# Sums of feed-forward weights made once by GpSimd and read back from device memory

## What was changed

The weight sums leave the up stages. During attention GpSimd takes 44 units (2 layers, 11 pairs, `w1` and `w3`). For each it loads the raw weights with conversion, makes the four sums with four operations of its own, and stores the seven operands in bfloat16 in an internal device tensor `wcs`. The conversion of `w2` is spread over the same loop, one piece a unit. In the up stages SyncE's queue loads the seven operands of each pair, all of them, from `wcs`. VectorE no longer makes weight sums; the token sums of a stage are split, T1 and T2 ahead of the first block sums and T3 and T4 behind them. Attention's epilogue steps are spread in smaller portions, the remaining side items are taken from pair 5 on in fives, and the loads of the residual are tied to steps. Buffers move in SBUF to make room. The core of the diff:

```diff
-        w13 = [view(o_, [128, 2, 8, 256], BF16) for o_ in (133, 189)]
-        wsum = [view(o_, [128, 3, 2, 512], BF16).rearrange("p s w (k c) -> p s w k c", k=4) for o_ in (141, 207)]
-        part = [[view(165 + 2 * i, [128, 512], F32) for i in range(3)], [view(o_, [128, 512], F32) for o_ in (173, 175, 213)]]
+        w7 = [[view(o_, [128, 7, 4, 128], BF16) for o_ in os_] for os_ in ((133, 140), (189, 207))]
...
-                        product("P1", w, W[w], True, w13[sl][:, w, 0:4, 0:128], B11)
+                        product("P1", w, W[w], True, w7[sl][w][:, A11_], B11)
                         Y[w] = free_bank("Y%d" % w, l, blk, p)
-                        product("P2", w, Y[w], True, w13[sl][:, w, 4:8, 0:128], B21)
+                        product("P2", w, Y[w], True, w7[sl][w][:, A12_], B21)
                     for w in range(2):
                         pe.wait_ge(*snap.at("1", w, l, blk, p))
-                        pe.wait_ge(*w_sum.at("S2", l, blk * NP + p))
                         pe.wait_ge(*t_sum.at(2, st))
-                        product("P6", w, W[w], False, wsum[sl][:, 1, w], T2)
+                        product("P6", w, W[w], False, w7[sl][w][:, S2_], T2)
                     for w in range(2):
                         Z[w] = free_bank("Z%d" % w, l, blk, p)
-                        product("P5", w, Z[w], True, wsum[sl][:, 0, w], T1)
+                        product("P5", w, Z[w], True, w7[sl][w][:, S1_], T1)
                         pe.wait_ge(*snap.at("2", w, l, blk, p))
-                        pe.wait_ge(*w_sum.at("S3", l, blk * NP + p))
                         pe.wait_ge(*t_sum.at(3, st))
-                        product("P7", w, W[w], False, w13[sl][:, w, 0:4, 128:256], T3)
+                        product("P7", w, W[w], False, w7[sl][w][:, S3_], T3)
                     for w in range(2):
                         pe.wait_ge(*snap.at("3", w, l, blk, p))
                         pe.wait_ge(*t_sum.at(4, st))
-                        product("P4", w, W[w], False, w13[sl][:, w, 4:8, 128:256], T4)
+                        product("P4", w, W[w], False, w7[sl][w][:, A22_], T4)
                         pe.wait_ge(*block_sum.at("22", w, l, blk, p))
-                        pe.wait_ge(*w_sum.at("S4", l, blk * NP + p))
-                        product("P3", w, Z[w], False, wsum[sl][:, 2, w], B22)
-                    for _ in range(3 if p >= 3 else 0):
+                        product("P3", w, Z[w], False, w7[sl][w][:, S4_], B22)
+                    for _ in range(5 if p >= 5 else 0):
...
-            def weight_sums(l, p):
-
-                raw_, s_ = w13[p % 2], wsum[p % 2]
-                A11, A21 = raw_[:, :, 0:4, 0:128], raw_[:, :, 0:4, 128:256]
-                A12, A22 = raw_[:, :, 4:8, 0:128], raw_[:, :, 4:8, 128:256]
-                for w in range(2):
-                    dve.wait_ge(*w13_in[p % 2][w].at(l, p))
-                V.tensor_tensor(out=s_[:, 0], in0=A21, in1=A22, op=ALU.add).then_inc(*w_sum.up("S1", l, p))
-                dve.wait_ge(*w_sum.now())
-                V.tensor_tensor(out=s_[:, 1], in0=s_[:, 0], in1=A11, op=ALU.subtract).then_inc(*w_sum.up("S2", l, p))
-                V.tensor_tensor(out=A21, in0=A11, in1=A21, op=ALU.subtract).then_inc(*w_sum.up("S3", l, p))
-                dve.wait_ge(*w_sum.at("S2", l, p))
-                V.tensor_tensor(out=s_[:, 2], in0=A12, in1=s_[:, 1], op=ALU.subtract).then_inc(*w_sum.up("S4", l, p))
...
                     steps(root, 3)
+                    steps(epi, 1)
                 else:
-                    steps(epi, 3)
-                if c == 251:
-                    weight_sums(0, 0)
...
-            def token_sums(st):
-
-                for t in range(8):
-                    dve.wait_ge(*emptied(("nt", st, t) if st else ("nt", t)))
-                V.tensor_tensor(out=T1, in0=B12, in1=B11, op=ALU.subtract).then_inc(*t_sum.up(1, st))
-                dve.wait_ge(*t_sum.now())
-                V.tensor_tensor(out=T2, in0=B22, in1=T1, op=ALU.subtract).then_inc(*t_sum.up(2, st))
-                V.tensor_tensor(out=T3, in0=B22, in1=B12, op=ALU.subtract).then_inc(*t_sum.up(3, st))
-                dve.wait_ge(*t_sum.at(2, st))
-                V.tensor_tensor(out=T4, in0=B21, in1=T2, op=ALU.subtract).then_inc(*t_sum.up(4, st))
+            def token_sums(st, first):
+
+                if first:
+                    for t in range(8):
+                        dve.wait_ge(*emptied(("nt", st, t) if st else ("nt", t)))
+                    V.tensor_tensor(out=T1, in0=B12, in1=B11, op=ALU.subtract).then_inc(*t_sum.up(1, st))
+                    dve.wait_ge(*t_sum.now())
+                    V.tensor_tensor(out=T2, in0=B22, in1=T1, op=ALU.subtract).then_inc(*t_sum.up(2, st))
+                else:
+                    V.tensor_tensor(out=T3, in0=B22, in1=B12, op=ALU.subtract).then_inc(*t_sum.up(3, st))
+                    dve.wait_ge(*t_sum.at(2, st))
+                    V.tensor_tensor(out=T4, in0=B21, in1=T2, op=ALU.subtract).then_inc(*t_sum.up(4, st))
...
+                    if p == 0:
+                        token_sums(4 * l + blk, True)
                     block("11", 0, 1, "Y", "P2")
                     block("11", 1, 1, "Y", "P2")
+                    if p == 0:
+                        token_sums(4 * l + blk, False)
                     gate_block("11", 1, 0, 0)
+                    if l == 0 and blk == 0 and p < 5:
+                        steps(epi, 3)
                     block("22", 0, 3, "Z", "P5")
                     block("22", 1, 3, "Z", "P5")
                     gate_block("22", 3, 1, 1)
-                    if q + 1 < 2 * NP:
-                        weight_sums(l, q + 1)
+                    if l == 0 and blk == 0 and p < 5:
+                        steps(epi, 3 if p < 4 else 100)
                     block("12", 0, 2, "Z", "P3")
                     dve.wait_ge(*grp.at("P4", 1, *at))
                     dve.wait_ge(*ev_act.at("W0", *at))
                     V.tensor_tensor(out=GT[2 * p + 1][:, 0:512], in0=bank(banks.of("W1", *at)), in1=sil21, op=ALU.mult).then_inc(*gated.up("21", *at))
                     block("12", 1, 2, "Z", "P3")
                     gate_block("12", 2, 0, 1)
-                    if l == 0 and blk == 0 and p < 3:
-                        steps(epi, 14)
-                    for _ in range(3 if p >= 3 else 0):
...
-
-            for l in range(2):
-                for j in range(NJ):
-                    nc.gpsimd.dma_start(out=w2s_d[l][:, :, j, :].rearrange("h p c -> p h c"), in_=w2_d[l][j * 128:(j + 1) * 128, :].rearrange("p (h c) -> p h c", h=2)).then_inc(*w2_cast[l].up16())
-
-            def load_w13(l, p):
-                cs = slice((p % NP) * 256, (p % NP + 1) * 256)
-                nc.gpsimd.dma_start(out=w13[p % 2][:, 0, :, :], in_=rows(w1_d[l][:, cs])).then_inc(*w13_in[p % 2][0].up16(l, p))
-                nc.gpsimd.dma_start(out=w13[p % 2][:, 1, :, :], in_=rows(w3_d[l][:, cs])).then_inc(*w13_in[p % 2][1].up16(l, p))
-
-            def ffn_loads(l):
-                for p in range(2, 2 * NP):
-                    pool.wait_ge(*grp.at("P3", 1, l, (p - 2) // NP, (p - 2) % NP))
-                    load_w13(l, p)
-
-            pool.wait_ge(*side.at("op0", 15, 2))
-            load_w13(0, 0)
-            load_w13(0, 1)
-            ffn_loads(0)
+            pool.wait_ge(*ev_dve.at("fold", 1))
+
+            def raw_load(u):
+
+                b, l, p = u % 2, u // (2 * NP), u // 2 % NP
+                if u >= 2:
+                    pool.wait_ge(*wraw_out[b].at(u - 2))
+                nc.gpsimd.dma_start(out=wraw[b], in_=rows((w1_d, w3_d)[u % 2][l][:, p * 256:(p + 1) * 256])).then_inc(*wraw_in[b].up16(u))
+
+            def raw_sums(u):
+
+                b, l, p, w = u % 2, u // (2 * NP), u // 2 % NP, u % 2
+                A11, A21 = wraw[b][:, 0:4, 0:128], wraw[b][:, 0:4, 128:256]
+                A12, A22 = wraw[b][:, 4:8, 0:128], wraw[b][:, 4:8, 128:256]
+                S1, S2, S4 = wsums[:, 0], wsums[:, 1], wsums[:, 2]
+                pool.wait_ge(*wraw_in[b].at(u))
+                if u >= 1:
+                    pool.wait_ge(*wsum_out.at(u - 1))
+                nc.gpsimd.tensor_tensor(out=S1, in0=A21, in1=A22, op=ALU.add).then_inc(*wsum_made.up("S1", u))
+                pool.wait_ge(*wsum_made.at("S1", u))
+                nc.gpsimd.tensor_tensor(out=S2, in0=S1, in1=A11, op=ALU.subtract).then_inc(*wsum_made.up("S2", u))
+                nc.gpsimd.tensor_tensor(out=A21, in0=A11, in1=A21, op=ALU.subtract).then_inc(*wsum_made.up("S3", u))
+                pool.wait_ge(*wsum_made.at("S2", u))
+                nc.gpsimd.tensor_tensor(out=S4, in0=A12, in1=S2, op=ALU.subtract).then_inc(*wsum_made.up("S4", u))
+                place = wcs_d[l][p, w].rearrange("q s (k c) -> q (s k) c", k=4)
+                nc.gpsimd.dma_start(out=place[:, 0:8, :], in_=wraw[b][:, :, 0:128]).then_inc(*wraw_out[b].up16(u))
+                pool.wait_ge(*wsum_made.at("S3", u))
```

(104 more changed lines are left out.)

15 lines of the change are left out of this document (removed).

## The program it belongs to

```python
def swiglu(h, w1, w3, w2):                 # D_MODEL 1024, D_FF 2816
    return (jax.nn.silu(h @ w1) * (h @ w3)) @ w2

def reference(...):
    h = x
    for i in range(DEPTH):                 # DEPTH 2
        hn = rms_norm(h, norm_mix_g[i])
        m = even_mixer(...) if i % 2 == 0 else odd_mixer(...)
        h = h + m
        hn = rms_norm(h, norm_ffn_g[i])
        h = h + swiglu(hn, ffn_w1[i], ffn_w3[i], ffn_w2[i])
    return rms_norm(h, final_norm_g)
```

## The kernel as it stood

| | |
|---|---|
| Time, median of 3 runs (range) | 1988.83 us (1986.59 to 1989.62) |
| The profiled execution's own time | 1988.78 us |
| Its span, slowest core (core 1) | 1987.7 us |
| Busy: TensorE, VectorE, ScalarE, GpSimd | 90%, 56%, 52%, 7% of the span |
| 130 to 815 us, attention: TensorE busy | 627.4 of 685 us |
| 815 to 985 us, first up stage: TensorE busy, granted clock | 137.8 of 170 us, 0.92 |
| 1070 to 1225 us, second up stage: TensorE busy, granted clock | 144.0 of 155 us, 0.99 |
| Up matmuls (L774), 2464 of them: busy, idle before them | 563.0 us, 64.8 us |
| Block sums of VectorE (L1521), 264: busy | 177.4 us |
| HBM read, written | 206.84 MB, 19.92 MB |

### Profiler output for the unedited kernel

The page is one execution under the profiler, slowest core; times in us unless marked ns, Lnnn a source line. Parts: engine busy times, 40 slices in busy tenths (PEclk is TensorE's granted clock), DMA queues, the critical chain, the costliest instruction groups (busy, mean ns, idle before and its releaser), DMA issues.

```text
span 1987.7 us, 35918 instructions; the slowest of 8 cores (1972.5 to 1987.7 us)
## 1 busy us (share of the span) xinstructions
PE 1798.9 (90%) x12527; PEld 971.5 (49%) x12527; DVE 1117.7 (56%) x2300; ACT 1036.6 (52%) x1479; POOL 131.7 (7%) x171
## 2 busy tenths in 40 slices
PE   5899999999969998878799998999998989999995
PEld 3675555666546665434344443444444434444442
DVE  4774545545536577765552775323557665266665
ACT  3555888888868887533420344146764442033421
POOL 0000000002110000010100110010010110011000
PEclk7999999999989999989999999999999999999997
DMA  9423220002999104054750464523033676046442
GB/s 232 134 70 65 82 55 24 7 1 57 162 186 153 36 19 66 10 62 57 122 112 1 58 82 52 111 57 61 12 43 82 84 85 112 1 50 81 62 154 85
DMA packets 147406, 148.33 MB, mean 75 GB/s; under 512 B 10400, under 2 KB 129440, under 8 KB 146464
## 3 DMA queue, kind: packets, MB, share of 16 engines
q0 software_dynamic: 118288, 69.22, 29.2%
q1 hardware_dynamic: 28800, 76.57, 12.7%
q10 hardware_dynamic: 144, 0.26, 0.0%
HBM read 206.84 MB, written 19.92 MB: 114 GB/s over the span
## 4 chain that ended last, share of the span: by engine, by line
PE 64%; DVE 11%; DMA 9%; issue 8%; ACT 7%; DVEq 1%; POOL 0%; SPq 0%; ACTq 0%; POOLq 0%
PE psum L774 16%; PE psum L823 11%; PE psum L649 10%; PE psum L632 6%; DMA arena<-w 4%; PE psum L861 3%; PE psum L834 3%; PE psum L842 2%; PE psum L702 2%; DVE arena L1521 2%; ACT arena L1034 2%; PE psum L694 1%; ACT arena L1060 1%; ACT arena L895 1%; DMA arena<-w_in 1%
## 5 line engine op out<-in xcount | busy, mean ns | idle before, releaser
L774 PE MATMUL psum<-arena 128*128 128x512 bf16 x2464 | 563.0, 389 | 64.8 <-ACT arena L1060 57.6
L774 PEld LDWEIGHTS psum<-arena 128*128 128x128 bf16 x2464 | 241.0, 100 | 384.2 <-issue 126.1
L649 PE MATMUL psum<-arena 128*128 128x129 bf16 x4096 | 316.2, 222 | 4.6 <-DVE arena L1340 3.7
L823 PE MATMUL psum<-arena 128*128 128x512 bf16 x1408 | 308.0, 379 | 0.0
L649 PEld LDWEIGHTS psum<-arena 128*128 128x128 bf16 x4096 | 253.2, 98 | 102.3 <-issue 71.7
L1521 DVE TENSOR_TENSOR arena<-psum,arena 128x512 f32<-128x512 f32 x264 | 177.4, 685 | 183.8 <-ACT arena L1060 175.2
L1030 ACT ACTIVATE arena<-psum 128x1024 bf16<-128x1024 f32 x244 | 243.0, 1022 | 69.7 <-PE psum L633 64.7
L1064 ACT ACTIVATE arena<-arena 128x512 f32<-128x512 f32 x132 | 83.1, 630 | 290.8 <-DVE arena L1521 290.8
L632 PE MATMUL psum<-arena 64*128 64x512 bf16 x512 | 176.8, 382 | 45.2 <-ACT arena L1034 31.7
L823 PEld LDWEIGHTS psum<-arena 128*128 128x128 bf16 x1408 | 136.9, 98 | 161.2
L1060 ACT COPY arena<-psum 128x512 f32<-128x512 f32 x264 | 145.9, 579 | 115.6 <-PE psum L774 115.3
(11 more groups left out here) (165 smaller groups left out, 1884.8 us busy)
## 6 DMA issues: line engine op xcount, KB each, us to landing
arena<-w POOLq DMA_DIRECT2D x88, 512.0 KB, 10.1
arena<-x SPq DMA_DIRECT2D x48, 512.0 KB, 9.6
w2s<-w POOLq DMA_DIRECT2D x44, 256.0 KB, 56.2
arena<-dft SPq DMA_DIRECT2D x8, 1024.0 KB, 5.7
out<-arena SPq DMA_DIRECT2D x15, 512.0 KB, 2.7
arena<-w2s SPq DMA_DIRECT2D x4, 1792.0 KB, 12.5
arena<-wown SPq DMA_DIRECT2D x8, 576.0 KB, 5.2
arena<-gvecs SPq DMA_DIRECT2D x8, 512.0 KB, 6.0
```

The costliest lines, as they stand in the source:

```text
L649: i = mm(psum[:, c0:c0 + 129], lhsT=Pb[G % 4][:, idx * 128:(idx + 1) * 128], rhs=Vp[h // 2][:, kt, h % 2, 0:129], start=(pos == 0 and idx ...
L774: i = mm(bank(b), lhsT=left[:, kk, :], rhs=right[:, kk, :], start=(first and kk == 0), stop=(kk == 3), skip_group_check=True)
L823: i = mm(bank(b), lhsT=GT[j][:, t * 128:(t + 1) * 128], rhs=W2h[half][j], start=(j == 0), stop=(j == NJ - 1))
```

## Forecast, written ahead of the run

The prediction took TensorE to bound the up stages: 43 us gained from its waits, less 10 us (8 us attention, 2 us loads), made 33 us and 1956 us, range 1934 to 1998 us.

## Measured

The kernel now needs 3.8% less time.

The kernel after takes 1915.07 us, median of four runs, against 1989.22 us before in four runs. The ratio is 0.9624, with a 95% interval of 0.9603 to 0.9645: 74 us faster. One of the four runs after was in a slower state, 2078.7 us, with one die at a lower granted clock; the ratio leaves it out, and the other three took 1911.7 to 1917.1 us. The forecast was 1956 us with a range of 1934 to 1998 us, so the direction was right and the gain more than twice the forecast one.

What follows compares the result with a forecast made beforehand.

Steps and rivals of the forecast that it cites:

- The bound and the mechanism: Up stages: TensorE bounds; VectorE's four weight sums delay ScalarE's SiLU and the copies behind it, costing TensorE 57.6 us in 40 waits.
- The term for the waits: Up stages: of TensorE's 57.6 us of waits for ScalarE's copies, about 43 us go, 16 us regular and 27 us long.
- regular wait: Up stages, each pair: TensorE's 0.41 us wait for ScalarE's copy goes, about 40 times, or 16 us.
- the rest: Long waits at starts of up stages and in first pairs, 41 us, of which two thirds, 27 us, were counted as gain.
- The loads: Up stages: loads of pairs move more bytes without conversion, one pair ahead, and land in time; 2 us of loss.
- GpSimd's rate: Attention: about 1 us an addition, 176 us in all; 11 to 13 us a unit, 44 units ending before about 815 us.
- The strong way to the other side: Attention: units take 17 us, sums end near 880 us, TensorE waits, kernel about 2025 us; slower by over 0.2%: chance 0.17.
- The loss in attention: Attention: extra traffic and GpSimd's work beside VectorE delay some operations; 8 us of loss.

## Review

### Why the gain was more than twice the forecast

**The bound and the mechanism: right.** I said that TensorE bounds the up stages and waits in them for ScalarE's copies, because VectorE's four weight sums delay a SiLU that stands ahead of the copies in ScalarE's order. The main cause of the 74 us is this. The kernel before with nothing but these sums left out took 1917.7 us, 72 us less. The kernel after with VectorE's work put back in the old place took 2011.8 us, with up stages of 639.4 us where it has 546.1 us, and before 643.7 us. The account of the 74 us: 72 us for the sums, 18 us for the new order of VectorE's other work (together, in one kernel, 91 us: 1897.3 us), at most 8 us for the early loads, less some 25 us for the work that was moved into attention.

**The term for the waits: too small by more than half, and this is the step that failed.** I took a gain of 43 us from the 57.6 us that TensorE waited for the copies: 16 us for a regular wait of 0.41 us in each pair, and two thirds of the rest, which I placed at the starts of stages and in the first pairs. The up stages gained 97.6 us. Three things were wrong or left out.

- One pair stood for all. The pair that I read lies early in its stage. In the last three pairs of the first three up stages ScalarE squares residual tiles between the delayed SiLU and the copies, and the waits there, 2.69 us each in the second stage, made 25.9 of the 57.6 us. The same 2.6 us of sums thus cost over six times more where ScalarE had no slack. So the largest part of "the rest" did not lie where I put it. It came from the place of the sums: with them at the end of the pair TensorE waited 0.44 us at most in those pairs, while with only the order of the other work changed the waits of 2.69 us stayed. With the sums gone TensorE stands there for 0.34 us at most, and nearly all of the waits went: the idle time before the up matmuls fell from 64.8 to 3.5 us, 61.3 us.
- Busy time counted as fixed. I subtracted only idle time from the stage. But the up matmuls themselves fell from 563.0 to 535.0 us, 28 us, with the same 2464 matmuls. Where the waits were long the granted clock was 0.95 (second stage, from 1178 us on) or 0.91 (first stage); where they were short it was 1.00, and after it is 1.00 in all four stages. Of TensorE's two levels, 1.2 and 2.4 GHz, part of these matmuls ran at the lower one; by the granted clock of the four stages before (0.91, 0.98, 0.98, 0.99) that is at most about 25 of the 28 us. The Trainium skill, on its page "TensorE: Matmul & The Clock Gate", section "HAM oscillation — how this bites in real kernels", describes such a fall of the clock, there where matmuls wait for loads at every step; the trace agrees, here behind waits for ScalarE's copies, with 231 ns of busy time for a matmul beside 219 ns.
- The order of the rest of VectorE's work. Token sums in two halves, epilogue steps in small portions and the side items taken later were in the diff, and my sum had no term of their own for them. With this order alone the kernel took 1970.7 us, 18 us less than before, 12 of them in the first up stage. They are a part of the 97.6 us and not on top of the idle and the busy time above.

61.3 and 28.0 us make 89.3 of the 97.6 us. The other 8 us lie in the side items that run between the pairs of the first up stage, 48 matmuls of an output projection: before, TensorE waits 10.3 us for VectorE ahead of them and is busy with them for 9.8 us, after, 3.6 and 7.6 us.

**The loads: right that they land in time, and I put 2 us of loss on them.** They gave a little. With the sums left out and the order changed but the loads still converting, the up stages took 554.2 us, against 546.1 us after; 5.5 us of that is one wait for a load in the first stage. So loading without conversion was at most 8 us of the gain. The conversion was not the bottleneck, although its DMA queue looked busy (51.6% of the engines' time in the second up stage): the loads had a lead of a pair, and in the kernel before the weight sums waited for one only six times, 9.5 us in all.

**GpSimd's rate: nearly right.** I gave a unit, the raw load, the four additions and the stores of one piece of weights, 11 to 13 us and it took 13.7 us; the last one was done by about 797 us, before the first up stage. The strong way to the other side, sums still running at the first up stage, did not come about. An addition of 512 columns takes 1.2 to 1.35 us in the mean, where I had estimated 1 us.

**The loss in attention: too small, which hid part of the first error.** I wrote 8 us. The first up matmul starts 13.5 us later in the mean over the cores (834.9 against 821.4 us), and 25.7 us later on the slowest core of each profile, which sets the time. With the new order and without weight sums, and with no new work in attention, it starts at 815.8 us, so the work that was moved there costs 19 us. With GpSimd's additions left out the start was 823.0 us and the kernel took 1898.8 us: 12 of the 19 us are the additions, which lengthen VectorE's operations beside them (1223 to 1360 ns, and 284 to 531 ns), so that TensorE waits 22.2 us for the bias products instead of 3.7 us. The other 7 us go with loads, stores and their issues; what of these it is, no run separates, and 6.6 us is also what the mean start moved in the kernel with VectorE's sums put back, whose attention was not changed.

In the time of the slowest core the additions cost 16 us (1915.1 against 1898.8 us). The rest is then worth about 9 us: the kernel without any of the moved work took 1897.3 us with up stages that were 8 us longer. The moved work also spreads the cores: the first up matmul starts between 819.8 and 823.7 us before, between 824.2 and 846.5 us after, between 812.6 and 833.1 us with the additions left out, and between 812.4 and 819.3 us with none of the moved work. So the spread comes with the loads and stores and not with the additions, and the time, which is the slowest core's, pays for it.

The account of the slowest cores: 97.6 us from the up stages, less 25.7 us in front of them, plus 4 us elsewhere, is 75.7 us, the difference of the spans.

### What to carry to other kernels

When one engine's extra work makes the engine that bounds wait, read the wait at several places of the stage before it is multiplied, above all where the engine between them has extra work of its own, and look at the granted clock there: the waits cost their own length and the slower matmuls behind them. A steady wait of 0.4 us in a pair can be the tip of a chain that is worth 70 us. Work moved to an idle engine under another stage has a price there too, here 19 us in the mean and 25 us on the slowest core; the cheapest first step, moving the four operations to another place in VectorE's order, already gave 32 us.

### What the runs showed of the hardware

- GpSimd's bf16 addition of 128x512 takes 1.15 us in the median of each of its four lines and 2.21 us at the longest. Of the 176 on the slowest core, the 39 beside which VectorE ran nothing that works on SBUF alone took at most 1.16 us, and each of the 40 that took over 1.2 us had such an operation beside it. These lines are GpSimd's timeline in the kernel after:

```profile
749.63 2.13 POOL L1684 TENSOR_TENSOR arena<-arena 128x512 bf16<-128x512 bf16 x1
...
777.28 1.16 POOL L1684 TENSOR_TENSOR arena<-arena 128x512 bf16<-128x512 bf16 x1
```

- The disturbance is mutual and depends on where VectorE reads: operations on SBUF alone were lengthened, sums of a PSUM bank and an SBUF tensor were not (556 and 555 ns). The Trainium skill, page "SBUF — State Buffer", section "SBUF: two separate sides", says that VectorE and GpSimd share a pair of ports, which one instruction holds to its end. The trace agrees: most operations keep their length and a few grow by about one addition. The small operations of 370 ns in the mean have a median of 164 ns, as without additions, and the longest took 1020 ns; the 60 bias products with no addition beside them took at most 1227 ns, the 35 others up to 2381 ns.
- Behind waits of 2.0 to 2.8 us TensorE's granted clock fell to 0.50 in some cases and not in others. In the second up stage before it fell behind two of three waits of 2.69 us, in the fourth behind its one wait of 2.04 us, and in the third it stayed at 1.00 behind a wait of 2.81 us. Where the waits were 1.6 us at most, in the second to the fourth stage, it was 1.00.
